# Products of probabilities and values, written to the two halves of the partitions in turn

### Which function is being tuned?

```python
# sparse attention, 8 heads of width 64 in 2 groups that share keys and values
o_c = jnp.einsum('bghqn,bgnd->bghqd', p_c, v_cmp)        # 15 compressed keys
o_s = jnp.einsum('bghqk,bgqkd->bghqd', p_s, v_sel)       # selected keys
o_w = jnp.einsum('bghqk,bgkd->bghqd', p_w, v_w)          # keys of the window
o = gb[..., 0:1] * o_c + gb[..., 1:2] * o_s + gb[..., 2:3] * o_w
...
h = h + jnp.concatenate([o_gla, o_nsa], axis=-1) @ w_out[l]
```

### What does the change do?

The loop over the parity of the heads, which was outside the loop over the five tiles of keys, is now inside. Operands, outputs, number of matmuls and waits are the same; the order in which the matmuls of a group are issued is another.

```diff
                 for g in range(NG):
                     pe.wait_ge(A_["pT_ready"], g + 1)
+                    o = lambda par: psum[par * ND:(par + 1) * ND, 3, g * 2 * TO:(g + 1) * 2 * TO]\
+                        .rearrange("p (i r) -> p i r", i=2)
+                    heads = lambda v, par: v.rearrange("p (i e r) -> p i e r", i=2, e=2)[:, :, par, :]
+                    for j in range(4):
+                        a, kt = divmod(j, NT)
+                        at_ = kt * 256 + a * P + g * ND
+                        for par in range(2):
+                            pe.matmul(o(par), proj2[:, SL_V, at_:at_ + ND], heads(pT[:, g, j, :], par),
+                                      start=(j == 0), stop=False)
                     for par in range(2):
-                        o = psum[par * ND:(par + 1) * ND, 3, g * 2 * TO:(g + 1) * 2 * TO].rearrange("p (i r) -> p i r", i=2)
-                        heads = lambda v: v.rearrange("p (i e r) -> p i e r", i=2, e=2)[:, :, par, :]
-                        for j in range(4):
-                            a, kt = divmod(j, NT)
-                            at_ = kt * 256 + a * P + g * ND
-                            pe.matmul(o, proj2[:, SL_V, at_:at_ + ND], heads(pT[:, g, j, :]), start=(j == 0), stop=False)
-                        mm = pe.matmul(o, vcmp[:, g, :], heads(pTc[:, g, :]), start=False, stop=True)
+                        mm = pe.matmul(o(par), vcmp[:, g, :], heads(pTc[:, g, :], par), start=False, stop=True)
                 mm.then_inc(A_["o_done"], 1)
```

### What did one profiled run look like?

How to read it: one execution, slowest core, us unless ns; L and a number is a source line. 1 busy time by engine, 2 the same in 40 slices (tenths; PEclk the granted TensorE clock), 3 DMA queues, 4 the chain that set the end, 5 groups by cost and what they waited for, 6 DMA issues and landing times.

```text
span 747.8 us, 11369 instructions; the slowest of 8 cores (737.5 to 747.8 us)
## 1 busy us (share of the span) xinstructions
PE 662.0 (89%) x4870; PEld 556.5 (74%) x4870; DVE 482.8 (65%) x670; ACT 315.5 (42%) x388; POOL 82.8 (11%) x116
## 2 busy tenths in 40 slices
PE   8999999999999999999999999999999998143333
PEld 7998878899999999988888888887999675000001
DVE  3685787876777857667978777455666112874444
ACT  4545666344557765445444454433455111010000
POOL 1300006002000000000000000103120001533320
PEclk9999999999999999999999999999999978655555
DMA  8665555433323345557787986588797991799995
GB/s 253 207 211 174 186 184 195 170 113 113 121 106 113 122 161 170 189 194 225 235 267 255 305 286 230 175 279 268 259 273 237 330 344 71 226 338 344 345 342 210
DMA packets 24770, 165.03 MB, mean 221 GB/s; under 512 B 3213, under 2 KB 3765, under 8 KB 5648
## 3 DMA queue, kind: packets, MB, share of 16 engines
q1 hardware_dynamic: 18960, 128.05, 51.2%
q0 software_dynamic: 5744, 36.25, 14.4%
q10 hardware_dynamic: 16, 0.01, 0.0%
HBM read 164.16 MB, written 0.14 MB: 220 GB/s over the span
## 4 chain that ended last, share of the span: by engine, by line
PE 57%; DMA 21%; DVE 14%; ACT 6%; issue 2%; SPq 0%; POOL 0%; ACTq 0%; DVEq 0%
PE psum L167 14%; PE psum L168 14%; PE psum L169 14%; DMA ring<-in_w_stream 11%; DMA own_ring<-in_experts,expert 7%; DVE wL L163 6%; ACT wH L155 4%; DMA own_late_l<-in_experts,last_half 3%; PE psum L1212 2%; PE psum L1007 1%; DVE own_ring L2601 1%; PE psum L2258 1%; PE psum L190 1%; PE psum L1021 1%; DVE gate L1716 1%
## 5 line engine op out<-in xcount | busy, mean ns | idle before, releaser
L163 DVE TENSOR_TENSOR wL<-ring,wH 128x2048 fp32r<-128x2048 f32 x85 | 194.7, 2290 | 105.5 <-ACT wH L155 105.1
L155 ACT ACTIVATE wH<-ring 128x2048 fp32r<-128x2048 f32 x84 | 160.8, 1914 | 176.1 <-DMA ring<-in_w_stream 94.4
L167 PE MATMUL psum<-in_parts,wH 128*128 128x256 f32 x296 | 84.9, 287 | 0.3 <-DVE wL L163 0.3
L190 PE MATMUL psum<-in_parts,wH 128*128 128x512 f32 x352 | 84.5, 392 | 0.0
L168 PE MATMUL psum<-in_parts,wH 128*128 128x256 f32 x296 | 83.8, 283 | 0.0
L169 PE MATMUL psum<-in_parts,wL 128*128 128x256 f32 x296 | 83.8, 283 | 0.0
L190 PEld LDWEIGHTS psum<-in_parts,wH 128*128 128x128 f32 x352 | 64.7, 188 | 12.4
L167 PE MATMUL psum<-wH,in_parts 128*128 128x512 f32 (+1 forms) x176 | 64.7, 368 | 0.2 <-DVE wL L163 0.2
L168 PE MATMUL psum<-wL,in_parts 128*128 128x512 f32 (+1 forms) x176 | 63.6, 361 | 0.0
L169 PE MATMUL psum<-wH,in_parts 128*128 128x512 f32 (+1 forms) x176 | 63.5, 361 | 0.0
L167 PEld LDWEIGHTS psum<-in_parts,wH 128*128 128x128 f32 x296 | 56.8, 192 | 1.2 <-DVE wL L163 0.5
(11 more groups left out here) (523 smaller groups left out, 1299.9 us busy)
## 6 DMA issues: line engine op xcount, KB each, us to landing
ring<-in_w_stream SPq DMA_DIRECT2D x85, 1024.0 KB, 6.1
own_ring<-in_w_own SPq DMA_DIRECT2D x12, 1024.0 KB, 11.0
ring<-in_w_own SPq DMA_DIRECT2D x4, 1024.0 KB, 14.0
own_beside<-in_w_own SPq DMA_DIRECT2D x3, 1024.0 KB, 10.6
own_late_h<-in_w_own SPq DMA_DIRECT2D x3, 1024.0 KB, 10.6
w<-in_cmp_w POOLq DMA_DIRECT2D x2, 1024.0 KB, 12.6
x<-in_w_own SPq DMA_DIRECT2D x2, 1024.0 KB, 12.6
own_at_w<-in_w_own SPq DMA_DIRECT2D x2, 1024.0 KB, 8.3
```

The costliest lines, as they stand in the source:

```text
L155: act.activation(wH[:, slot, :], ring[:, slot, :], ACT.Copy).then_inc(hi_ready, 1)
L163: dve.tensor_tensor(wL[:, slot, :], ring[:, slot, :], wH[:, slot, :].bitcast(F32), ALU.subtract).then_inc(split_ready, 1)
L167: pe.matmul(out_, lhs[0], rhs[0], start=start, stop=False)
L190: return pe.matmul(psum[:, bank + c, :], weights_of(slot, KD)[0][:, k, c * P:(c + 1) * P], in_parts[:, k, :, :].rearrange("p a t -> p (a t ...
```

### How fast was the old version?

| what | value |
|---|---|
| time, median of 3 runs | 744.46 us (744.23 to 744.52) |
| profiled execution, its own time | 749.56 us |
| its span on the slowest core (core 0) | 747.8 us |
| spans of the 8 cores | 737.5 to 747.8 us |
| mean granted clock, core 0 | 0.915 |
| TensorE busy | 662.0 us (89%) |
| VectorE busy | 482.8 us (65%) |
| ScalarE busy | 315.5 us (42%) |
| forty instructions of the block, L1966 and L1967 | 581.63 to 585.15 us |

### Did it help?

Run time stayed within half a per cent, down by 0.23%.

| | before | after |
|---|---|---|
| time, median of 20 runs | 744.58 us | 743.13 us |
| ratio, 95% interval | | 0.9977 (0.9970 to 0.9983) |
| profiled execution, span on its slowest core | 747.8 us | 741.3 us |

The ratio times 744.58 us is a saving of 1.7 us (1.3 to 2.2 us), 0.23%. The ratio leaves out the slow runs, two of 20 before and four of 20 after, in which some cores had a lower granted clock and the time was 774 to 823 us; the medians contain them and are 1.45 us apart.

The account below looks back on a forecast made before the run. The prediction took TensorE to bound the kernel where the change acts. From 744.46 us it subtracted a saving of 1.3 us in the block, all on the path, giving 743.2 us, with 742.1 to 744.8 us as the range.

Parts of the forecast that it names:

- TensorE bounds the kernel here: Products of probabilities and values: forty instructions fill 581.71 to 585.15 us without a gap, 3.44 us, 86 ns each.
- neighbours on different parts of the partitions go faster: Elsewhere, matmuls going round four quarters of the partitions take 29 ns (L1897) or 57 ns (L1212) each, against 86 here.
- The gain from overlap: In the forty-instruction block, some 53 ns per instruction instead of 86: 2.1 us, saving 1.3 us, bounds 0.6 to 2.0.
- all of it reaches the end: Behind the block, copy to catT, projection L1212 and later attention run in series, then expert gathers shift: whole 1.3 us saved.
- The way to the slower side: Granted clock falls some eight microseconds earlier, costing 1.8 us: 745.0 to 746.3 us; slower by over 0.2% had chance 0.08.
- The likeliest class: Whole kernel time within 0.2% of before, chance 0.59; faster by over 0.2% had 0.33.

### Why was the prediction right, and which term was missing?

**The main cause.** The change saves 1.70 us in the block of forty matmul instructions itself, 3.44 to 1.74 us in the chain of waits, and the kernel became 1.7 us faster (ratio 0.9977, 0.9970 to 0.9983). Two effects make up the 1.70 us. About 1.14 us is overlap: a matmul that writes the upper 64 partitions runs beside one that writes the lower 64. With the number of passages between 128 and 15 rows as in the changed kernel, but neighbours kept on one half, the block took 2.88 us; on alternating halves it took 1.74 us. The other 0.56 us is that alternating also puts the two matmuls with 15 rows of a group side by side, so that TensorE passes from 128 rows to 15 and back twice and not four times; taking away one more passage there and back, halves alternating, brought the block from 1.74 to 1.46 us. In the trace of the kernel before, the four starts from the last matmul of 128 rows over the two of 15 and back take 0.51 us, where matmuls of one shape on one half would take 0.23 us.

**That TensorE bounds the kernel here** held. VectorE waited for the block on all eight cores, 3.1 us before and 1.4 us after. What starts the block is not `pT`, though: on core 0 before, `pT` and `pTc` were written by 581.43 us, and the block follows at 581.71 us behind the matmul with `diag_o`, for which TensorE had waited 0.7 us.

**That neighbours on different parts of the partitions go faster** held, and by the reason given. Two other reasons were tested and fell: with another tile of values in the neighbour the block stayed at 1.75 us, so it isn't a shared stationary operand, and with neighbours in different banks of PSUM but on one half it stayed at 2.88 us, so it isn't the sum in one place. The Trainium skill says the same of separate tiles, in "TensorEngine Tiling (Array Packing)", section Tiling Modes: different tiles can load weights and multiply in parallel. The trace agrees for two tiles of 128 rows by 64 columns: sixteen instructions in the 0.61 us of eight.

**The gain from overlap** came near its estimate. The prediction took the whole 86 ns per instruction as the price of staying on one half, and 53 ns as the price of alternating, a saving of 1.3 us; measured, the overlap saves 1.14 us (2.88 to 1.74 us). The bounds, 0.6 to 2.0 us, held this and the whole 1.70 us. Two things in it were off and nearly made up for each other. Only 58 of the 86 ns are the price of one half; the other 28 ns are each instruction's share of the 0.28 us that every ten instructions spend on passing to 15 rows and back, which overlap doesn't touch. And the caution that "each f32 matmul is two instructions that still go to the same half" was not needed: 58 ns became 29 ns, a full halving. Halving all of the 86 ns would have given 43 ns, close to the measured 1.74 us / 40 = 44 ns, but for a wrong reason.

**The passages between shapes** were put at nothing: the prediction has no term for them. They gave 0.56 us, a third of the 1.70 us, and are why the block saved 0.4 us more than forecast. They could have been read from the rows before: 0.25 us for two instructions of 15 rows but 0.61 us for eight of 128 rows is 125 ns against 76 ns apiece, for the same 64 columns. The same page of the Trainium skill, "TensorEngine Tiling (Array Packing)", section Tiling Modes, Key Properties, says that changing the tiling mode drains TensorE. A price of 0.28 us for a passage there and back agrees with that, if 15 rows are another mode than 128; the trace doesn't name modes. It isn't rows alone that count. At the start of the block, kernel after, the rows stay 128 and the stationary columns go from 128 to 64:

```profile
581.48 0.28 PE L1956 MATMUL psum<-diag_o,gla_o 128*128 128x128 f32 x1
581.68 0.39 PE L1967 MATMUL psum<-pT,proj 128*64 128x64 f32 x6
```

The two starts are 0.20 us apart, where matmuls of 128 columns start 0.11 us apart (below). Yet a transpose with 15 columns between others with 128, in the kernel before, cost nothing:

```profile
579.74 0.27 PE L1952 MATMUL psum<-ident,sc 128*15 128x128 f32 x1
...
579.85 0.60 PE L1951 MATMUL psum<-ident,sc 128*128 128x128 f32 x4
```

The next one starts 0.11 us later, which is the pace of the row of four: (0.60 - 0.27) / 3 = 0.11 us. So some changes of columns are paid for and some are not; what tells them apart wasn't tried.

**That all of it reaches the end** held within the intervals. The change itself took 1.7 us (1.3 to 2.2) off the kernel for 1.70 us of block. With the block five times over, 13.8 us more of block made the kernel 13.7 us longer (12.1 to 15.3; ratio 1.0184, 1.0162 to 1.0205), and the two orders, five times over, were 8.0 us apart for 8.5 us expected, on four runs each. Nothing behind the block is seen to absorb or multiply it, though a tenth of it more or less would not be seen.

**The way to the slower side**, a clock that falls earlier, didn't happen. The granted clock of 0.81 from 590 us that it started from was no property of the kernel: six of the eight cores of the same execution had 1.00 from 590 to 610 us, and all eight had it after the change.

**The forecast time**, 743.2 us, is the measured 743.13 us to 0.1 us by luck: the saving in the block was 0.4 us larger than forecast, the kernel before came out at 744.58 us over 20 runs and not 744.46 us, and the medians are only 1.45 us apart where the ratio gives 1.7 us. The likeliest class was within 0.2%; the measured 0.23% lies beyond it by no more than its interval (0.17 to 0.30%), and the 0.56 us of the passages carry it there: 1.14 us alone would have been 0.15%.

### What carries over to other kernels?

Where small matmuls write 64 partitions or fewer, issue neighbours to different parts of the partitions, whatever else they share: here that halved the time, 58 ns per instruction to 29. Put matmuls with few rows together, as each passage there and back cost 0.28 us, as much as five instructions in series. A block of 3.4 us in a kernel of 744 can give no more than that, so first read its length and whether its consumer waits for it.

### What did the hardware show that was not expected?

Issued half by half, four matmuls to the lower half and then four to the upper, the sixteen instructions still overlapped: 0.90 us where sixteen on one half took 1.07 us, three starts of 58 ns less. If every start waited for the one issued before it, only one start could be saved at the switch. The instructions that had started can be counted. The first two windows are of this kernel, the third of the kernel whose sixteen stay on one half; each begins with the first instruction (us, busy time of PE and PEld with counts, PEclk, DMA share, GB/s):

```profile
608.79:609.07 0.28, 0.28 (x4) 0.28 (x5) 1.00 0.51 205
608.79:609.26 0.47, 0.47 (x11) 0.47 (x12) 1.00 0.63 244
606.28:606.75 0.47, 0.47 (x8) 0.47 (x9) 1.00 1.11 296
```

After 0.47 us eleven had started, and eight on one half. The eighth start on one half comes 0.46 us after the first, and starts on one half are 58 ns apart, so the three more can't all have come behind it: the upper half began while matmuls of the lower half, issued earlier, had not started. The records don't name the half; this is worked out from the counts. "TensorE: Matmul & The Clock Gate" in the Trainium skill, Part 3, has matmuls start in strict order; if so, 1.07 - 0.06 = 1.01 us would be expected, and 0.90 us was measured.

No overlap of that kind is seen in the kernel before, whose four quarters are each 0.86 us although the half changes between them. There the matmuls with 15 rows stand between the halves; that they are what prevents it fits the runs and wasn't tried by itself.
